# Weights loaded ahead of their pass in a three-pass decoder layer on eight cores

## The edit

- The staging of the attention weights grows from two tiles to eight, and lies where the recurrence's `w_in` tile was. All eight loads are issued in the recurrence pass, after its last projection. The attention pass no longer loads them; its bias tables share that memory and are loaded once the eight blocks are converted.
- The clearing of `ones64`, `kmeta` and `kz` moves from VectorE to GpSimd.
- Of the 22 blocks of `w_up`, 6 (48 loads) are issued by GpSimd in the attention pass from chunk 50 on, one load a step; 10 more (80 loads) from chunk 63 on, eight a step. A chunk has five steps.
- The other 6 blocks and `w_down` are issued in the FFN pass only after the fifth chunk is squared (`f_sq[4]`).
- Tiles of both passes are reordered so that these places are free in time.

```diff
@@ tiles of the attention pass
+    eall = sb("eall", [128, 9216])
+    wsc = [eall[:, i * NAB * 128:(i + 1) * NAB * 128] for i in range(8)]
+    EB = [eall[:, i:i + 2048].rearrange("p (g c) -> p g c", g=2) for i in (0, 2048, 6144)]
+    EBm = [eall[0:16, i:i + 1024].rearrange("p (g c) -> p g c", g=2) for i in (4096, 5120, 8192)]
...
-    wsc = [xrc[i][:, 0:NAB * 128] for i in range(2)]
@@ rwkv_sp
+        q.wait_ge(*p_pj[PROJ_SEQ[-1]])
+        for dk in range(8):
+            ld_wa.done(e.dma_start(out=wsc[dk], in_=w_in_d[dk * 128:(dk + 1) * 128, NRB * 128:(NRB + NAB) * 128]), dk if dk < 7 else "end")
         pass_end(e, q, "sp", 0)
@@ new
+    EARLY_WU, LATE_WU = 6, 10
+
+    def fetch_wu(e, q, count, blocks):
+
+        for n in range(q.fetched, min(q.fetched + count, 8 * blocks)):
+            fc, dk = n // 8, n % 8
+            ins = e.dma_start(out=wu[fc][:, dk, :], in_=w_up_d[fc, dk * 128:(dk + 1) * 128, :])
+            ld_wu[fc // 3].done(ins, "end" if dk == 7 and (fc % 3 == 2 or fc == NFC - 1) else (fc, dk))
+            q.fetched = n + 1
@@ attn_act
         for dk in range(0, 8, 2):
-            ins = e.activation(out=w_at[:, dk, :], in_=wsc[0], func=AF.Copy, scale=pc[:, N1 + dk:N1 + dk + 1])
-            wc_act.done(ins._wait_ge(*ld_wa[0][dk]), dk)
+            ins = e.activation(out=w_at[:, dk, :], in_=wsc[dk], func=AF.Copy, scale=pc[:, N1 + dk:N1 + dk + 1])
+            wc_act.done(ins._wait_ge(*ld_wa["end"]), dk)
@@ attn_pe: the wait for set_c moves behind the first projections
-        q.wait_ge(*set_c["end"])
         q.wait_ge(*wc_act[6])
         q.wait_ge(*wc_dve[7])
...
                 if k == 0:
+                    q.wait_ge(*set_c["end"])
@@ attn_pool: the memsets of attn_dve stand here now, then the loads of w_out, then
...
             if ch is not None and k in (1, 2):
                 weigh(ch, k - 1)
+            if ch == CSB[-1][0] and k == 0:
+                q.wait_ge(*p_v[NT - 1, c_n(NT - 1) - 1])
+                q.wait_ge(*qk[NT - 1, 5])
+            if ch is None and prev is None:
+                continue
+            if ch is None or ch >= CSB[-1][0]:
+                fetch_wu(e, q, 8, EARLY_WU + LATE_WU)
+            elif ch >= HALO_CH + 2:
+                q.wait_ge(*sc_p[HALO_CH + 1, 1, 1])
+                q.wait_ge(*sc_m[HALO_CH + 1, 1])
+                fetch_wu(e, q, 1, EARLY_WU)
         pass_end(e, q, "pool", 1)
@@ attn_sp
-        load(0)
+        for xi in range(3):
+            load(xi)
         ld_gd.done(e.dma_start(out=grd[:, :], in_=grd_d[:, :]))
-        for dk in range(8):
-            if dk >= 2:
-                q.wait_ge(*(wc_dve if dk % 2 else wc_act)[dk - 2])
-            ld_wa[dk % 2].done(e.dma_start(out=wsc[dk % 2], in_=w_in_d[dk * 128:(dk + 1) * 128, NRB * 128:(NRB + NAB) * 128]), dk)
-            if dk < 5:
-                load(dk + 1)
+        for xi in range(3, 6):
+            load(xi)
+        q.wait_ge(*wc_act[6])
+        q.wait_ge(*wc_dve[7])
         for v in range(3):
             table(v)
@@ ffn_pool
-        for fc in range(NFC):
-            for dk in range(8):
-                ins = e.dma_start(out=wu[fc][:, dk, :], in_=w_up_d[fc, dk * 128:(dk + 1) * 128, :])
-                ld_wu[fc // 3].done(ins, "end" if dk == 7 and (fc % 3 == 2 or fc == NFC - 1) else (fc, dk))
+        q.wait_ge(*f_sq[4])
+        fetch_wu(e, q, 8 * NFC, NFC)
         for fc in range(NFC):
             ld_wd.done(...)
```

More of the change, by code:

```diff
@@ L68, in __init__ @@
         self.seen = {}
+        self.fetched = 0
     def wait_ge(self, sem, value):
@@ L249, in build_program @@
     sb = alloc(es_c)
+    eall = sb("eall", [128, 9216])
+    wsc = [eall[:, i * NAB * 128:(i + 1) * NAB * 128] for i in range(8)]
+    EB = [eall[:, i:i + 2048].rearrange("p (g c) -> p g c", g=2) for i in (0, 2048, 6144)]
+    EBm = [eall[0:16, i:i + 1024].rearrange("p (g c) -> p g c", g=2) for i in (4096, 5120, 8192)]
     w_at = sb("w_at_bf", [128, 8, NAB * 128], BF16)
+    uTc = sb("uTc", [128, 8, 512], BF16)
+    sqb = [sb("sqb%d" % i, [128, 512]) for i in range(2)]
+    qf = [sb("qf%d" % i, [128, 512]) for i in range(3)]
+    rs = [sb("rs%d" % i, [128, 512]) for i in range(3)]
+    utc = [sb("utc%d" % i, [128, D], BF16) for i in range(2)]
     w_out = sb("w_out_bf", [128, 8, D], BF16)
@@ L257, in build_program @@
     xrc = [sb("xrc%d" % i, [128, D]) for i in range(3)]
-    utc = [sb("utc%d" % i, [128, D], BF16) for i in range(2)]
     stc = sb("stc", [128, 16])
[L260 to L263, removed]
     qn = [sb("qn%d" % p, [128, 4, 512], BF16) for p in range(2)]
@@ L271, in build_program @@
     rden = sb("rden", [128, 512])
-    EB = [sb("EB%d" % v, [128, 2, 1024]) for v in range(3)]
-    EBm = [sb("EBm%d" % v, [16, 2, 512]) for v in range(3)]
     grd = sb("grd", [128, 392])
     gst = sb("gst", [128, 160])
-    wsc = [xrc[i][:, 0:NAB * 128] for i in range(2)]
     print("[mem] attention pass free bytes/partition:", nc.sbuf_bytes_remaining)
@@ L283, in build_program @@
     sb = alloc(es_b)
-    wu = [sb("wu%d" % i, [128, 8, 256], BF16) for i in range(NFC)]
+    u2T = [sb("u2T%d" % i, [128, 8, 514], BF16) for i in range(2)]
+    hal = [sb("hal%d" % i, [128, 88]) for i in range(2)]
+    st2_all = sb("st2", [128, 8])
+    st2 = [st2_all[:, 4 * i:4 * i + 4] for i in range(2)]
+    cb = sb("cb", [128, 56])
+    wu = [sb("wu%d" % i, [128, 8, 256], BF16) for i in range(6)]
+    nw = sb("nw", [128, D])
+    hb = [sb("hb%d" % i, [128, D]) for i in range(2)]
+    wu += [sb("wu%d" % i, [128, 8, 256], BF16) for i in range(6, NFC)]
     w_dn = sb("w_dn_bf", [128, NFC, D], BF16)
     cw = sb("cw", [128, 44 * 3])
-    cb = sb("cb", [128, 44])
-    u2T = [sb("u2T%d" % i, [128, 8, 514], BF16) for i in range(2)]
-    nw = sb("nw", [128, D])
     actT = sb("actT", [128, NFC, 512], BF16)
-    hb = [sb("hb%d" % i, [128, D]) for i in range(2)]
     hd = [sb("hd%d" % i, [128, D]) for i in range(2)]
     u2tok = [sb("u2tok%d" % i, [128, D], BF16) for i in range(2)]
-    hal = [sb("hal%d" % i, [128, 88]) for i in range(2)]
-    st2 = [sb("st2_%d" % i, [128, 4]) for i in range(2)]
     cA = [sb("cA%d" % i, [128, 512]) for i in range(2)]
@@ L1103, in build_program @@
     NT = len(CSB)
-    ld_wa = [dsig("ld_wa%d" % i) for i in range(2)]
+    ld_wa = dsig("ld_wa")
     ld_wo = dsig("ld_wo")
@@ L1109, in build_program @@
     ld_gd = dsig("ld_gd")
-    set_c, g_wb, g_mx, g_sh = on("dve_guard", 4)
+    set_c, = on("pool_setc", 1)
+    g_wb, g_mx, g_sh = on("dve_guard", 3)
     g_sk, = on("act_guard", 1)
@@ L1385, in residual @@
             a_x.done(ins._wait_ge(*p_wo[ch, half]), (ch, half))
[L1387 to L1393, removed]
         for dk in range(1, 8, 2):
-            ins = e.tensor_scalar(out=w_at[:, dk, :], in0=wsc[1], scalar1=pc[:, N1 + dk:N1 + dk + 1], scalar2=None, op0=ALU.mult)
-            wc_dve.done(ins._wait_ge(*ld_wa[1][dk]), dk)
+            ins = e.tensor_scalar(out=w_at[:, dk, :], in0=wsc[dk], scalar1=pc[:, N1 + dk:N1 + dk + 1], scalar2=None, op0=ALU.mult)
+            wc_dve.done(ins._wait_ge(*ld_wa["end"]), dk)
         ins = e.tensor_tensor(out=gst[:, GP:GP + 64], in0=grd[:, 0:64], in1=grd[:, 64:128], op=ALU.mult)
@@ L1459, in weigh @@
             sc_m.done(ins._wait_ge(*sc_e[ch, g, 2]), (ch, g))
+        e.memset(ones64[:, :], 1.0)
+        e.memset(kmeta[:, :, :, :], 0.0)
+        for i in range(3):
+            for g in range(2):
+                for hf in range(2):
+                    ins = e.memset(kz[i][g][hf][:, :], 0.0)
+        set_c.done(ins, "end")
         q.wait_ge(*set_c["end"])
@@ L1754, in ffn_sp @@
         ld_cf.done(e.dma_start(out=cw[:, :], in_=cw_d[:, :]), "cw")
-        ld_cf.done(e.dma_start(out=cb[:, :], in_=cb_d[:, :]), "end")
+        ld_cf.done(e.dma_start(out=cb[:, 0:44], in_=cb_d[:, :]), "end")
         for i, (kind, ci) in enumerate(H_ORDER):
```

## What the kernel has to compute

```python
h = concat([meta, x], axis=1)                       # 16 meta tokens ahead of 8192
u = rms_norm(h, norm1_w)
p = u @ w_in                                        # (1024, 1792 + 768)
y_rwkv = rwkv7_mixer(p[..., :RWKV_IN], ...)         # 8 heads of 64, sequential state
y_attn = swa_mixer(p[..., RWKV_IN:], ...)           # 8 q heads, 2 kv heads, window 128
h = h + concat([y_rwkv, y_attn], axis=-1) @ w_out
u = rms_norm(h, norm2_w)
hid = causal_conv3(u @ w_up) + conv_b               # (1024, 5632)
gate, val = split(hid, 2, axis=-1)
h = h + (silu(gate) * val) @ w_down                 # (2816, 1024)
return h[:, N_META:]
```

## The kernel as it stood

| | before |
|---|---|
| time, median of 3 runs | 3041.9 us (3039.77 to 3082.57) |
| profiled execution, its own time | 3032.8 us |
| profiled execution, span of the slowest core (core 2) | 3031.3 us |
| spans of the 8 cores | 3003.7 to 3031.3 us |
| PE / VectorE / ScalarE / GpSimd busy | 71% / 56% / 57% / 24% |
| attention pass, core 2 | 1971 to 2405 us |
| FFN pass, core 2 | 2405 us to the end |

### Its profile

How to read it: one execution, slowest core, us unless ns; L and a number is a source line. 1 busy time by engine, 2 the same in 40 slices (tenths; PEclk the granted TensorE clock), 3 DMA queues, 4 the chain that set the end, 5 groups by cost and what they waited for, 6 DMA issues and landing times.

```text
span 3031.3 us, 85756 instructions; the slowest of 8 cores (3003.7 to 3031.3 us)
## 1 busy us (share of the span) xinstructions
PE 2148.3 (71%) x35553; PEld 1320.4 (44%) x35684; DVE 1710.5 (56%) x2840; ACT 1717.1 (57%) x3460; POOL 715.5 (24%) x1166
## 2 busy tenths in 40 slices
PE   2577777777777777766666666626788566979797
PEld 1355545554555556544444444413334233434343
DVE  2666556655666556565666665622333267586774
ACT  3667767766777767666655665425554244344331
POOL 0322212221222213121122111002222391121121
PEclk9778887788777777877787787758899789989999
DMA  5000010000100000000000000060110394201101
GB/s 147 29 30 3 30 30 31 17 16 30 30 30 3 30 30 10 17 16 16 16 16 16 16 2 2 2 199 14 42 56 35 80 172 92 70 20 65 35 35 42
DMA packets 57018, 119.34 MB, mean 39 GB/s; under 512 B 7008, under 2 KB 30560, under 8 KB 56640
## 3 DMA queue, kind: packets, MB, share of 16 engines
q1 hardware_dynamic: 26112, 93.96, 9.3%
q0 software_dynamic: 30528, 19.90, 5.0%
HBM read 116.42 MB, written 17.30 MB: 44 GB/s over the span
## 4 chain that ended last, share of the span: by engine, by line
PE 38%; DVE 24%; ACT 21%; issue 12%; DMA 3%; POOL 1%; SPq 0%; DVEq 0%; ACTq 0%; POOLq 0%
PE pb L501 11%; PE pcq L534 6%; PE pcq L1602 4%; ACT utok L718 2%; PE pb L1233 2%; PE pcq L1224 2%; DVE TT L939 2%; PE pb L1184 2%; DVE NL L928 2%; PE pb L1602 2%; DVE At L912 2%; PE pbf L552 1%; DVE t L901 1%; ACT NL L791 1%; DVE t L914 1%
## 5 line engine op out<-in xcount | busy, mean ns | idle before, releaser
L501 PE MATMUL pb<-uT,w_in_bf 128*128 128x256 bf16 (+2 forms) x1815 | 349.0, 353 | 58.2 <-ACT lwbuf L729 38.3
L501 PEld LDWEIGHTS pb<-uT,w_in_bf 128*128 128x128 bf16 x1872 | 190.8, 109 | 199.3 <-issue 99.6
L738 ACT ACTIVATE tmp<-pb,pc 128x256 f32<-128x256 f32 (+2 forms) x234 | 131.8, 567 | 254.7 <-PE pb L501 253.8
L939 DVE TENSOR_TENSOR TT<-pcq,TT 128x512 bf16<-128x512 f32 x325 | 209.5, 682 | 92.8 <-PE pcq L534 92.3
L534 PE MATMUL pcq<-NL 64*64 64x64 bf16 x9360 | 223.5, 206 | 42.9 <-DVE S L967 23.8
L534 PEld LDWEIGHTS pcq<-NL 64*64 64x64 bf16 x9360 | 199.1, 121 | 107.3 <-issue 102.2
L1034 POOL COPY carry<-tmp 128x1 f32<-128x1 f32 x234 | 43.5, 186 | 846.3 <-ACT tmp L738 845.8
L1594 PE MATMUL pcq<-u2T,wu 128*128 128x512 bf16 x914 | 217.1, 387 | 18.2 <-DVE hal L1697 12.5
L534 PE MATMUL pcq<-TT,NL 64*64 64x64 bf16 x5200 | 151.7, 207 | 83.6 <-ACT NL L791 44.8
L791 ACT ACTIVATE NL<-pcq 128x512 bf16<-128x512 f32 x325 | 190.1, 597 | 8.1 <-PE pcq L534 7.3
L534 PEld LDWEIGHTS pcq<-TT,NL 64*64 64x64 bf16 x5200 | 128.6, 122 | 117.5 <-issue 105.4
(11 more groups left out here) (248 smaller groups left out, 5345.1 us busy)
## 6 DMA issues: line engine op xcount, KB each, us to landing
xb<-xl SPq DMA_DIRECT2D x65, 512.0 KB, 3.8
hb<-hmid SPq DMA_DIRECT2D x33, 512.0 KB, 3.6
wu<-w_up POOLq DMA_DIRECT2D x176, 64.0 KB, 6.9
xbc<-xl SPq DMA_DIRECT2D x18, 512.0 KB, 6.5
hmid<-xrc SPq DMA_DIRECT2D x17, 512.0 KB, 2.8
out<-hb SPq DMA_DIRECT2D x16, 512.0 KB, 2.7
w_dn_bf<-w_down POOLq DMA_DIRECT2D x22, 256.0 KB, 17.9
kbuf<-w_in SPq DMA_DIRECT2D x4, 896.0 KB, 6.1
```

What stands on the lines that cost most here:

```text
L501: ins = e.matmul(b[:, 0:W], w_in[:, dk, cc * 128:(cc + 1) * 128], uT[:, dk, 0:W], start=(dk == 0), stop=(dk == 7))
L738: ins = e.activation(out=tmp[z % 2][:, 1:W + 1], in_=ringP["pj", t, cc][:, 0:W], func=AF.Copy, scale=pc[:, MU + cc:MU + cc + 1])
L939: ins = e.tensor_tensor(out=TT[x][n][:, :, :], in0=two(ringC["T", ch, lev]), in1=TT[x][o][:, :, :], op=ALU.add)
```

## On the chip

Change in run time: -1.0%.

The changed kernel takes 3012.7 us (median of 4 runs, 3006.2 to 3025.9) against 3041.1 us for the kernel before (median of 4). The ratio, estimated from the single runs, is 0.9900, with a 95% interval of 0.9862 to 0.9939: 1.0% faster. (The two medians alone give 0.9907.

What follows compares the result with a forecast made beforehand. The prediction took PE to be idle for missing data where the change acts. Pass start 30 plus FFN start 12, minus 3 and 7 for moved loads, gave 32 us off 3041.9: 3010 us, range 2992 to 3033 us.

Steps and rivals of the forecast that it cites:

- The pass start: Attention pass's first load to ScalarE's first square: with weights already in place, 12 us in place of 42, so 30 us saved.
- The FFN's start: Three loads of the attention result on the FFN pass's chain: with the other weights held back, 12 us counted as saved.
- The loads moved into attention: FFN weight loads issued by GpSimd in the attention pass: 3 us lost for early ones, 7 us for late ones.
- The 3 us: Attention pass: 48 early loads cost GpSimd 25 us over ten chunks, mostly in idle time; 3 us exposed.
- The 7 us: Attention's end: 56 late loads push the last weighting from 2384.5 to near 2398; PE takes it up at 2390; 7 us show.
- The other side: Attention chunks wait for GpSimd: all 128 moved loads show, 68 us against 42 saved, giving 3068 us; no own chance given.

## Review

### Why the prediction was right

The prediction was 3010 us, and 3012.7 us was measured. The main cause of the outcome is the start of the attention pass: with the attention weights loaded ahead and nothing else changed about the loads, the kernel took 0.9900 of the time before (0.9883 to 0.9917), the same ratio as the whole change. The terms of the prediction, one by one, with stages as means of the eight cores:

- **The pass start, 30 us.** It was said that with the attention weights in place four conversions of about 1 us and a wait for the guard table would be left between the pass's first load and ScalarE's first square, 12 us in place of 42. Measured: 10.4 us in place of 40.5, so 30.1 us. Before, the DMA engines were at a share of 0.80 to 1.05 and moved 229 to 261 GB/s through all of that time (core 2). When the eight loads were put back into the pass, though into eight tiles, 16.6 us of the 30.1 were lost, and the ratio rose to 0.9960 (0.9942 to 0.9978).
- **The FFN's start, 12 us.** It was said that the loads of the attention result are long because the weight loads run beside them. Measured from the FFN's first load to the first up-projection: 36.2 us to 25.6 us, so 10.6 us. With the wait for the fifth squared chunk alone taken away, so that the remaining weights were loaded at once, it was 36.8 us again.
- **The loads moved into attention, 3 + 7 us lost.** The 3 us stood for the 48 early loads of `w_up`, one a step. With these 48 and none of the late ones, the stage from the first square to the last residual was 0.4 us longer than before: they fit into GpSimd's idle time. The 7 us stood for the 56 late loads that GpSimd issues before it last weights the scores of the meta keys; they were said to delay this by 13.5 us, of which 7 show, since PE comes to it late anyway. Measured: 12.3 us on core 2, and a stage 6.9 us longer with the late loads than without them. The 7 us were right in size, but the prediction had no clock in them: behind a wait of 3.59 us PE ran its last 24 value products at a granted clock of 0.50, its lower level (1.2 GHz), in 7.4 us, where they had taken 4.4 us at 1.00. That is 3.0 us of the 6.9 on this core, so that the 7 us fit is in part luck.
- **What was missing.** The sum had no term for the end of the attention pass, as if GpSimd would be done with its 80 late loads in time. It wasn't: from the last residual to the FFN's first load the time grew from 3.1 to 8.8 us, 5.7 us. With 64 late loads in place of 80, so that the last was issued earlier, it was 3.1 us again.
- **The other side.** The rival forecast, that every one of the 128 moved loads would show at 0.53 us, 68 us in all, was wrong: they cost 7.3 + 5.7 = 13.0 us.

By stages the sum is 30.1 + 10.6 - 7.3 - 5.7 = 27.7 us, against the 32 us that were forecast. It is near because its largest term was right; the missing 5.7 us and the 1.4 us too many at the FFN's start were offset only in part, by the 2.6 us too many that had been charged for the early loads. That the measured median came within 2.7 us of the forecast is luck: the interval of the ratio is 23 us wide.

What the prediction didn't ask is what the 80 late loads are for. With none of them the kernel took 2992.5 us, ratio 0.9863 (0.9844 to 0.9882), and the first round of up-projections took 130.4 us either way. By stages the late loads cost 6.9 + 5.7 = 12.6 us, more than the 10.6 us that holding the other loads back had won at the FFN's start, which is why the change as a whole is worth no more than its first part.

### What to carry to other kernels

At a boundary between passes, ask of each byte that the next pass needs whether it must be there at the boundary. The weights that held the first instruction were worth 30 us when moved ahead; of the FFN weights, which are consumed over 130 us, 48 loads ahead were enough, and the 80 beyond them cost 12.6 us and saved nothing (no run shows whether even the 48 are needed). Hold bulk loads back behind the few that the critical path waits for: here that halved the time of the latter, from 24.9 to 12.1 us for three loads on the chain. And count the issue of a load as work of the engine that issues it: 0.53 us each is free in its idle time and a delay right ahead of something that PE waits for.

### What the runs showed of the hardware that was not expected

**GpSimd's queue ends long after its last issue.** In the changed kernel GpSimd reached the end of the pass 9.5 us after the issue of its last load was over (2379.2 to 2388.7 on core 2). The busy time of the engines in these stretches (columns: stretch and us, then PE, PEld, DVE, ACT and POOL, then granted clock, DMA share, GB/s):

```profile
2379.20:2382.00 2.80, 0.00 (x0) 0.00 (x0) 0.04 (x1) 0.00 (x0) 0.00 (x0) 1.00 0.99 91
2382.00:2385.00 3.00, 0.00 (x0) 0.00 (x0) 0.00 (x0) 0.00 (x0) 0.00 (x0) 0.76 0.47 170
2385.00:2388.70 3.70, 0.00 (x0) 0.00 (x0) 0.00 (x0) 0.00 (x0) 0.00 (x0) 0.50 0.00 0
```

In the last 3.7 us the DMA engines moved nothing at all, so data in flight can account for the first 5.8 us at most. The Trainium skill's page "Perfetto Trace Analysis", section "DMA Instruction — SWDGE (GPSIMD)", says that the end shown for such a load is when descriptor generation ends, and lists the completion of the instruction itself after that. That the engine isn't free when its bar ends agrees with the gap here; how the 9.5 us arise no run shows.

**Memsets on GpSimd slow a conversion on VectorE, and the other way round.** These are groups of instructions of the changed kernel at the pass's start, where the two run at once (busy us, mean ns of one):

```profile
L1483 POOL MEMSET kz<- 128x512 bf16 x12 | 7.6, 678 | 0.0
...
L1412 DVE TENSOR_SCALAR w_at_bf<-eall,pc 128x896 bf16<-128x896 f32 x4 | 3.8, 1012 | 0.4 <-issue 0.4
```

and here of a variant that loads the attention weights at the start of their own pass, where the memsets were over when the conversions ran:

```profile
L1480 POOL MEMSET kz<- 128x512 bf16 x12 | 5.7, 525 | 0.0
...
L1409 DVE TENSOR_SCALAR w_at_bf<-eall,pc 128x896 bf16<-128x896 f32 x4 | 2.5, 682 | 26.1 <-DMA eall<-w_in 26.1
```

The conversion took 1012 ns in place of 682, the memset 678 in place of 525. The Trainium skill's page "SBUF — State Buffer", section "Who interferes with whom", says that a `tensor_scalar` can enter a mode that takes the port pair shared with GpSimd, and that the second to issue then waits for the whole instruction. The trace agrees in direction: each was slowed by the other. In size it shows less than a wait for a whole instruction each time: 330 ns more for a conversion, against memsets of 525 ns. It costs nothing here, since ScalarE's four conversions take 3.84 us anyway and the guards come later still.
